# Where two partial output sums are joined in a mixture-of-experts layer, and one swap in its block order

## The edit

```diff
-TAIL = 3
+TAIL = 4
...
-ORDER = "NPPMNWSMPMSWPSWMNPWPPWPWPWPMPMPMMNNN"
+ORDER = "NPPMNWSMPMSWPSWMMPWPPWPWPWPMPMPMNNNN"
```

## The program it belongs to

```python
def swiglu(t, wg, wu, wd):
    return (jax.nn.silu(t @ wg) * (t @ wu)) @ wd

# 512 tokens x 1024; 64 experts: wg, wu (1024, 256), wd (256, 1024), all f32
def routed_experts(t, idx, w, wg, wu, wd):
    # the assignments (token, expert, weight) are grouped into blocks of one expert
    ...
    out = out * buf_w[:, None].astype(out.dtype)
    y = jnp.zeros((T + 1, D), out.dtype).at[buf_tok].add(out)[:T]
    return y.astype(t.dtype)

x = x + g2[:, None, :] * (routed_experts(...) + swiglu(t, wg_shared, wu_shared, wd_shared))
```

## Where the time went without the edit

| what | value |
|---|---|
| median of 3 | 1194.2 us (1193.35 to 1195.97) |
| profiled execution | 1193.68 us |
| its span | 1191.9 us |
| granted TensorE clock, mean | 0.971 |
| PE busy | 1102.2 us (92%) |
| DVE, ACT, POOL busy | 511.0, 184.0, 186.2 us |
| DMA | 314.48 MB, mean 264 GB/s |

### Profiler output for the unedited kernel

The page is one execution under the profiler, slowest core; times in us unless marked ns, Lnnn a source line. Parts: engine busy times, 40 slices in busy tenths (PEclk is TensorE's granted clock), DMA queues, the critical chain, the costliest instruction groups (busy, mean ns, idle before and its releaser), DMA issues.

```text
span 1191.9 us, 15201 instructions
## 1 busy us (share of the span) xinstructions
PE 1102.2 (92%) x5227; PEld 536.0 (45%) x5227; DVE 511.0 (43%) x1239; ACT 184.0 (15%) x418; POOL 186.2 (16%) x215
## 2 busy tenths in 40 slices
PE   5999999999999999999999998999998788867894
PEld 3444444445888544445344543444443334322242
DVE  2477989583666222476333332333332222212132
ACT  4201000113565001121001010010100000000010
POOL 0010000011220000010132222223222212122132
PEclk9999999999999999999999998999999989988898
DMA  8986774405000303166999999999999999999975
GB/s 295 318 294 204 257 239 141 142 0 206 7 0 1 141 1 123 70 271 258 385 389 380 398 374 393 389 376 389 372 394 401 376 377 364 364 372 402 351 240 98
DMA packets 89432, 314.48 MB, mean 264 GB/s; under 512 B 11748, under 2 KB 38164, under 8 KB 65428
## 3 DMA queue, kind: packets, MB, share of 16 engines
q1 hardware_dynamic: 73988, 275.66, 60.0%
q0 software_dynamic: 13792, 35.68, 12.1%
q10 hardware_dynamic: 1584, 2.27, 0.5%
HBM read 296.50 MB, written 32.26 MB: 276 GB/s over the span
## 4 chain that ended last, share of the span: by engine, by line
PE 61%; SPq 21%; DMA 10%; DVE 3%; issue 2%; ACT 2%; POOL 0%; ACTq 0%; POOLq 0%; DVEq 0%
PE PS L1764 13%; PE PS L2071 13%; SPq L671 6%; SPq L675 6%; PE PS L2091 5%; PE PS L1944 5%; PE PS L1915 5%; SPq L685 4%; SPq L689 3%; PE PS L1848 3%; DMA R_Z<-w_up_e 3%; DMA R_XM<-w_up_e 3%; DMA R_WT<-w_up_e 2%; PE PS L1712 2%; PE PS L1824 2%
## 5 line engine op out<-in xcount | busy, mean ns | idle before, releaser
L2071 PE MATMUL PS<-R_Z,R_G 128*32 128x512 f32 (+2 forms) x560 | 180.3, 639 | 12.0 <-DMA R_XM<-w_up_e 6.8
L1569 DVE TENSOR_TENSOR R_G<-R_G,PS 128x256 f32<-128x256 f32 x44 | 26.9, 612 | 358.4 <-ACT R_G L1029 358.4
L2071 PE MATMUL PS<-R_WT,R_G 128*32 128x512 f32 (+2 forms) x464 | 133.8, 625 | 12.8 <-DMA R_WT<-w_up_e 12.8
L804 POOL DMA_INDIRECT R_G<-h_rows,gidx x48 | 50.1, 1043 | 421.3 <-DVE gidx L1558 295.7
L2071 PE MATMUL PS<-R_XM,R_G 128*32 128x512 f32 (+2 forms) x240 | 99.7, 642 | 8.0 <-DMA R_Z<-w_up_e 8.0
L1764 PE MATMUL PS<-R_WT,R_HSA 128*128 128x512 f32 x240 | 104.7, 594 | 0.6 <-DVE R_Z L1188 0.6
L1034 ACT ACTIVATE R_G<-PS 128x256 f32<-128x256 f32 x44 | 16.9, 385 | 529.3 <-PE PS L2079 529.3
L2071 PE MATMUL PS<-R_HSA,R_G 128*32 128x512 f32 (+2 forms) x224 | 77.0, 662 | 20.1 <-DMA R_Z<-w_up_e 20.1
L2071 PEld LDWEIGHTS PS<-R_Z,R_G 128*32 128x32 f32 (+2 forms) x560 | 53.3, 135 | 81.2 <-issue 81.2
L1590 DVE SCALAR_TENSOR_TENSOR R_G<-PS,slx,R_XM 128x512 f32<-128x512 f32 x88 | 66.0, 751 | 55.1 <-PE PS L2091 55.1
L2091 PE MATMUL PS<-R_Z,R_G 128*32 128x512 f32 (+2 forms) x280 | 83.9, 597 | 0.0
(11 more groups left out here) (295 smaller groups left out, 1513.0 us busy)
## 6 DMA issues: line engine op xcount, KB each, us to landing
R_Z<-w_gate_e SPq DMA_DIRECT2D x22, 1024.0 KB, 18.2
R_Z<-w_up_e SPq DMA_DIRECT2D x22, 1024.0 KB, 31.7
R_Z<-w_down_e SPq DMA_DIRECT2D x22, 1024.0 KB, 31.0
R_WT<-w_gate_e SPq DMA_DIRECT2D x21, 1024.0 KB, 18.1
R_WT<-w_up_e SPq DMA_DIRECT2D x21, 1024.0 KB, 31.4
R_WT<-w_down_e SPq DMA_DIRECT2D x21, 1024.0 KB, 33.3
R_WT<-ada_w SPq DMA_DIRECT2D x18, 1024.0 KB, 6.9
R_WT<-w_in SPq DMA_DIRECT2D x13, 1024.0 KB, 5.3
```

The costliest lines, as they stand in the source:

```text
L804: pool.indirect_dma_start(out=XG[0:rows(j), b, :], out_offset=None, in_=h2_dram, in_offset=bass.IndirectOffsetOnAxis(ap=gidx[b][0:rows(j), ...
L2071: ins = mm(PS[at:at + w, b, :].rearrange("p (g n) -> p g n", g=2), XT[:, b, k, at:at + w], WGU[loaded[h][0]][:, k], start=k == 0, stop=k = ...
```

## Forecast, written ahead of the run

GpSimd's join and scatters were taken to bound the end: join done at 1165.5 plus 23.0 us of scatters ends the span at about 1188.5, plus 1.8 us gives about 1190.5 us, between 1187.5 and 1195.0.

## On the chip

The edit hardly moved the run time (+0.27%).

The changed kernel took 1196.59 us (median of 13, 1195.54 to 1199.58) against 1194.04 us before (median of 13 in the same comparison, 1192.83 to 1195.97): a ratio of 1.0027, 95% interval 1.0019 to 1.0035. It is slower by 2.6 us, or 0.27%.

A forecast was written before the change was run, and what follows sets the result against it.

The forecast's parts named there:

- Who sets the end: End of the kernel: GpSimd's join and serial scatters set it; TensorE ends near 1179, the span at about 1188.5.
- When the join is issued: On GpSimd, at the step of block 40: join issued about 9.5 us earlier, near 1150.8.
- The scatters behind it: On GpSimd after the join: four scatters instead of three, 17.2 + 5.8 = 23.0 us to the span's end.
- How long the join is: Join on GpSimd: weights nearly all in, so it keeps 14.4 us, perhaps one more, and is done at 1165.5.
- The swap: On TensorE: one load fewer has come before the singles, so the last gate and up begins near 1162, 2 us later.
- The other side: Join among last weights takes 5 us or more longer, holds them back, TensorE's singles start late: 1197 us; slower 0.14.

## Review

### Why the prediction was wrong

The prediction was 1190.5 us, faster, by way of a join issued earlier; the kernel took 1196.59 us and is slower. The main cause is that the join, the one DMA on GpSimd's queue that adds 2 MB of `second_sum` to `out` in memory, now runs while the last weights are still being loaded: it landed 20.4 us after its issue (two traces: 20.50 and 20.35) where it took 13.1 us with nothing else running, and that eats most of the 8 to 9 us by which it is issued sooner. The fourth scatter that now waits behind it, 5.8 us, takes the rest and more. With the last expert's loads cut from 3 MB to 0.19 MB the changed kernel took 1191.26 us instead of 1196.90, with the join at 13.13 us; the same cut left the kernel before where it was (1192.67 against 1193.64 us, ratio 0.9995, interval 0.9986 to 1.0005).

- **Who sets the end.** The prediction said the chain on GpSimd, the join and the scatters in a row, and not TensorE. That held in both kernels: with the join cut to 8 rows the changed kernel took 1188.52 us, 8.4 us less, and the kernel before 1187.55 us, 6.1 us less.
- **When the join is issued.** Said: near 1150.8. Seen: 1152.43 and 1151.31. Right within 1.6 us.
- **The scatters behind it.** Said: 23.0 us for four. Seen: 23.6 and 23.0 us. Right.
- **How long the join is.** This is the step that failed: "The weights should be nearly all in by then, so I keep its 14.4 us, perhaps one more". The sum allows 14.7 us (1150.8 to 1165.5) from issue to next scatter; it took 21.8 and 21.6 us. The two traces end 9.3 and 7.4 us after the forecast end of the span at 1188.5, and 7.1 and 6.9 us of that are this term. With the last expert's loads cut, and the join back at 14.4 us to the next scatter, the changed kernel took 1191.26 us, 0.8 us from the forecast and 2.4 us below the kernel before. So an earlier join does pay where it keeps its length. That the time comes so near the forecast is in part luck: in the trace of that run, of an execution of 1194.08 us, the join is issued at 1155.09, 4.3 us later than forecast.
- **The swap.** Said: TensorE's last gate and up 2 us later, which also delays the join's issue by as much. Seen: 3.7 and 2.5 us later in the two traces. With the swap alone the kernel took 1194.89 us, 1.3 us more than before (ratio 1.001, interval 1.000 to 1.002), so it is barely measurable. With the join cut to 8 rows in both kernels the medians differ by 1.0 us and the single times overlap. How much of the difference in the traces is chance between executions stays open.
- **The other side.** The way to a slower kernel that the prediction named, a join 5 us or more longer because it meets the last weights, at 1197 us, is what happened; I gave slower 0.14, which was too little for a step that rested on the word "should". The last load was held back too: it landed 37.9 us after its issue, and 33.3 us with the join cut to 8 rows. But TensorE's last singles did not wait for it: gate and up of blocks 42 and 43 show no wait for a load.

The trace of before held the warning. Two rows of its DMA view, window 1125 to 1137, give the last expert's up and down weights (last number: us from issue to landing), and the window from 1150 to 1155 shows a DMA share of 0.78 (after the length and the engines come clock, DMA share and GB/s):

```profile
R_WT<-w_up_e SPq DMA_DIRECT2D x1, 1024.0 KB, 29.0
...
R_WT<-w_down_e SPq DMA_DIRECT2D x1, 1024.0 KB, 25.5
```

```profile
1150.00:1155.00 5.00, 5.00 (x13) 2.23 (x12) 0.00 (x0) 0.00 (x0) 2.76 (x2) 1.00 0.78 230
```

The up weights are issued at 1127.56 there and land near 1156.6, the down weights at 1136.64 and land near 1162.1, just behind the join's issue at 1160.31. A join issued at 1150.8 had to meet both: from there to 1166 the weight queue of that trace still moved 1.42 MB. Nor did the swap bring the end of the loads forward. It brought their issue forward, the last one from 1136.64 to 1129.84, but in the changed kernel with the join cut to 8 rows, where little disturbs the loads, the last one was issued at 1128.52 and landed near 1161.8, no sooner than before.

The bytes of the weights explain only about half of the longer join. The packets of the join took 48.3% of the 16 engines' time from 1152 to 1175, or 11.1 us on the mean, as long as alone (78.6% of 14 us, with the last expert's loads cut), and those of the weights 15.6%, or 3.6 us. As an estimate, shared evenly that is 14.7 us of work, where the join took 20.5 us to land; alone it was 11.0 us of work and 13.1 us to land. The remainder shows as the thin tail in which the engines are busy only in part.

Two places of the Trainium skill bear on this. "DMA: Bandwidth & Descriptors", in "Issuing engines are not separate DMA queues", says that DMAs issued by different engines run on the same 16 DMA engines and interleave. The runs here agree: 20.4 us among the weights, 13.1 us alone. The same page, in "Why a DMA increments its semaphore by 16 and not by 1", says that the 16 engines finish independently and that only the full count means that all data have landed. The thin tail of the join in the DMA view (busy tenths 8 down to 1 over some 8 us) fits that. Which engines were late, and whether it was the weights queued on them that made them so, no view used here shows.

### What to carry to other kernels

A large transfer that others wait for is priced by what runs beside it at its new time, not by its length at the old one: before moving it, read the DMA share of the stretch it moves to, and add to each load's issue the time it takes to land. Count what stands in line behind it as well: here the move put one more serial scatter of 5.8 us after the join, so it had to be issued and finished that much sooner only to break even. A gain that is the small difference of such terms (9 us sooner, 7 us longer, 6 us more in line) deserves a wide range.

### What the runs showed of the hardware

A byte of the accumulating copy, as the profile counts bytes, kept the DMA engines busy longer than a byte of weights. In the kernel before, with only the join running, the windows (length, busy times of the engines with their counts, granted clock, DMA share, GB/s) show 211 GB/s at a share of 1.07, and 375 GB/s at 0.99 with mostly weights:

```profile
1130.00:1140.00 10.00, 10.00 (x71) 4.22 (x64) 3.92 (x12) 1.26 (x3) 2.56 (x3) 1.00 0.99 375
...
1165.00:1170.00 5.00, 5.00 (x24) 2.89 (x23) 1.71 (x8) 1.26 (x3) 0.00 (x0) 1.00 1.07 211
```

A small transfer was slower among the weights too: with a join of 8 rows 8.0 us went by to the next scatter when it was issued at 1152.97 in the changed kernel (1.33 MB of weights moved from 1152 to 1162), and 3.5 us when it was issued at 1162.12 in the kernel before. This is one trace of each.
